# The delta-rule loop of the third block: how k, v and b are turned into token order

## The chip, the cores and the metric

One core of one Trainium2 chip runs the whole program. The metric is the device time of one execution in microseconds (us). The kernel before has a median of 4004.79 us over three runs.

## The reference, cut to what matters

Three blocks follow each other on x of shape (1, 1024, 1024). The change is in the third one, in its delta-rule scan over 8 heads of 64 (two heads side by side on the 128 partitions, four such pairs):

```python
def wkv7_scan(r, w, k, v, a, b):
    B, S, H, Dh = r.shape
    def step(state, inp):
        r_t, w_t, k_t, v_t, a_t, b_t = inp
        sa = jnp.einsum('bhij,bhj->bhi', state, a_t)
        state = (state * w_t[:, :, None, :] + sa[..., None] * b_t[:, :, None, :]
                 + v_t[..., None] * k_t[:, :, None, :])
        return state, jnp.einsum('bhij,bhj->bhi', state, r_t)
    ...
    state0 = jnp.zeros((B, H, Dh, Dh), jnp.float32)
    _, y = lax.scan(step, state0, xs)
    return jnp.moveaxis(y, 0, 1)
```

All of it is float32.

## The kernel before, in words

The kernel is one straight-line program for each engine, and engines wait for each other's counted steps (`rw_pe`, `rw_act`, `rw_dve` for TensorE, ScalarE and VectorE in this loop). The scan is done in chunks of L = 64 tokens, NCH = 16 of them. Data lie transposed, with channels on partitions and tokens along the free axis: r and a (in ABC), k_, v_ and b_, each as four blocks q of 128 channels, which are two heads of 64. `both_heads` (L3966) does a 64x64 matmul for each of the two heads, one on each half of the array; with crossed=True the result goes to the other half of the partitions, and such a pair uses the two quadrants of the array that the straight pair leaves free.

An iteration i of the loop (L3991 on TensorE, L4477 on ScalarE, L4787 on VectorE) works on three chunks: `now` c = i, `ahead` c1 = i + 1 and `far` c2 = i + 2. For the far chunk it makes the products of b and k with r and a (b_gram, k_gram), which VectorE masks into rb_ab and rk_ak, and begins the inverse of the triangular matrix by levels (x1, inv1, x2, inv2). For the chunk ahead it goes on with levels 3 to 5 and begins the output (begun). For the chunk now it reads the state (x_raw), turns that (x_in), solves (u), updates the state (state) and adds to the output (out). A level is: TensorE `level_x`, VectorE copy (L4780), TensorE `level_inv`, ScalarE copy (L4474), VectorE transposition (L4785).

The state update and begun need k, v and b with tokens on partitions: k_tok, v_tok3, b_tok. These come from `turned` (L3984): for each q and each half a 64x64 matmul with the identity, crossed, into the bank of another step: v beside level x2 into U_BANK, k beside x5 into STATE_BANK, b beside the last transposed inverse into TURN_BANK. ScalarE copies each of the three from its bank with one 128x256 activation (L4503, L4505, L4513). Each operand has two slots, by chunk modulo 2. x_in uses the same helper.

The order on each engine is the order in the text of the loop; the names in `rolling(...)` (L3404 to L3413) repeat it, so that a step's count is known. The pool brings the attention half of the mixer input back into C, where b_ lies (L3662), as soon as b is no longer read (L3659); TensorE needs it after the loop, behind `means(0)`.

## Time and profile before

| what | us |
|---|---|
| median of 3 runs | 4004.79 (3998.0 to 4005.99) |
| the profiled execution | 3997.29, span 3995.5 |
| TensorE busy | 3879.9 (97%) |
| VectorE busy | 2044.8 (51%) |
| ScalarE busy | 864.2 (22%) |
| the loop | from 2923 to 3109 in the span |

Times in the rows are microseconds from the start of the span unless they are marked ns. PE is TensorE's matmuls, PEld its weight loads, DVE is VectorE, ACT ScalarE, POOL GpSimd. A float32 matmul of the kind in this loop leaves two matmul records and two weight loads. A matmul's end is modelled: its length holds the way through the array, so matmuls that follow each other overlap in the records. "issue" is idle time for which the profile shows no releaser.

### The profile page before, as it was taken

Reading aid. Unit: us, or ns where it says so; the run is one execution under the profiler, and the core shown is the slowest. Engines: PE = TensorE matmul, PEld = TensorE weight load, DVE = VectorE, ACT = ScalarE, POOL = GpSimd, SP = SyncE. Lnnn points to the kernel's source line nnn. Section 1 sums busy time; section 2 is a strip of 40 time slices with the busy share of each in tenths; the row PEclk is TensorE's granted clock in tenths of the full one; section 3 lists DMA queues with packets and bytes.
Section 4 is the critical chain, followed back from the end, with each engine's and each line's share of the span. In section 5 each row is a group of like instructions: output and inputs, shape, how many; then the busy total and the mean of one; then the engine's idle time right before and its main releaser. Section 6 shows DMA issues by size and latency. Waiting matters only on the chain.

```text
span 3995.5 us, 47409 instructions
## 1 busy us (share of the span) xinstructions
PE 3879.9 (97%) x19044; PEld 2222.3 (56%) x19044; DVE 2044.8 (51%) x3450; ACT 864.2 (22%) x1662; POOL 1204.4 (30%) x952
## 2 busy tenths in 40 slices
PE   8999999999999999999999999999988999999999
PEld 4465444756664446665444444564467448888444
DVE  3657375636453423333599753353545547667311
ACT  3124110202011213221233221363133110110000
POOL 3313063635450210012165313000010137887310
PEclk9999999999999999999999999999999999999999
DMA  5421114434331220000101012101110121122321
GB/s 220 172 105 48 32 50 163 153 122 157 135 114 48 85 89 19 19 16 32 42 32 42 32 53 84 53 12 56 39 49 4 64 95 64 64 95 79 116 75 36
DMA packets 86289, 296.51 MB, mean 74 GB/s; under 512 B 10104, under 2 KB 13816, under 8 KB 81208
## 3 DMA queue, kind: packets, MB, share of 16 engines
q1 hardware_dynamic: 79368, 245.99, 17.7%
q0 software_dynamic: 6704, 47.49, 3.2%
q8 instruction: 153, 2.51, 0.3%
q14 instruction: 64, 0.52, 0.0%
HBM read 250.07 MB, written 41.24 MB: 73 GB/s over the span
## 4 chain that ended last, share of the span: by engine, by line
PE 82%; DVE 6%; issue 2%; ACT 2%; POOL 1%; DMA 1%; DVEq 0%; SPq 0%; ACTq 0%; POOLq 0%
PE bank L730 20%; PE bank L186 20%; PE bank L4219 8%; PE bank L1586 5%; PE bank L4282 4%; PE bank L3969 3%; PE bank L2612 2%; PE bank L4293 2%; PE bank L2701 1%; PE bank L2671 1%; PE bank L504 1%; PE bank L2655 1%; PE bank L3853 1%; PE bank L3837 1%; PE bank L2692 1%
## 5 line engine op out<-in xcount | busy, mean ns | idle before, releaser
L186 PE MATMUL bank<-H,ring 128*128 128x512 f32 x1600 | 696.2, 595 | 3.4 <-DVE H L663 1.8
L186 PEld LDWEIGHTS bank<-H,ring 128*128 128x128 f32 x1600 | 303.3, 191 | 385.9 <-issue 381.2
L730 PE MATMUL bank<-ABC,ring 128*128 128x512 f32 x568 | 250.2, 593 | 4.5 <-DVE ABC L2364 2.6
L3199 DVE SCALAR_TENSOR_TENSOR bank<-ABC,params,bank 128x1024 f32<-128x1024 f32 x184 | 237.3, 1290 | 8.4 <-DVE ABC L3176 0.5
L730 PEld LDWEIGHTS bank<-ABC,ring 128*128 128x128 f32 x568 | 107.4, 190 | 139.8 <-issue 136.3
L186 PE MATMUL bank<-ABC,ring 128*128 128x512 f32 x368 | 163.9, 596 | 0.7 <-DVE ABC L2366 0.7
L2556 POOL TENSOR_TENSOR ABC<-ABC 128x1024 f32<-128x1024 f32 x48 | 113.3, 2361 | 106.0 <-ACT ABC L2941 100.3
L730 PE MATMUL bank<-H,ring 128*128 128x512 f32 x320 | 140.9, 593 | 0.8 <-ACT ABC L2843 0.8
L3969 PE MATMUL bank<-H 64*64 64x64 f32 x3808 | 116.6, 227 | 22.3 <-issue 11.2
L3969 PEld LDWEIGHTS bank<-H 64*64 64x64 f32 x3808 | 103.3, 135 | 36.3 <-issue 15.7
L4994 DVE TENSOR_TENSOR ABC<-ABC,bank 128x256 f32<-128x256 f32 x216 | 85.1, 417 | 70.9 <-ACT ABC L4558 32.0
L186 PEld LDWEIGHTS bank<-ABC,ring 128*128 128x128 f32 x368 | 68.1, 190 | 86.7 <-issue 84.4
L730 PE MATMUL bank<-ABC,kept 128*128 128x512 f32 x256 | 112.0, 593 | 1.9 <-DVE ABC L2305 1.9
L730 PE MATMUL bank<-ABC,X 128*128 128x512 f32 x248 | 107.7, 592 | 0.0
L730 PEld LDWEIGHTS bank<-H,ring 128*128 128x128 f32 x320 | 60.6, 190 | 77.5 <-issue 77.5
L4558 ACT ACTIVATE ABC<-bank 128x256 f32<-128x256 f32 x63 | 24.2, 384 | 340.4 <-PE bank L4219 340.4
L730 PE MATMUL bank<-ABC 128*128 128x512 f32 x224 | 97.6, 592 | 0.0
L2612 PE MATMUL bank<-ABC,ring 128*128 128x512 f32 x208 | 94.2, 593 | 0.8 <-DVEq L3061 0.8
L3074 DVE CUSTOM_DVE_ANT_0 H<-bank,kept 128x1024 f32<-128x1024 f32 (+3 forms) x64 | 45.9, 755 | 86.4 <-PE bank L2655 86.4
L2531 POOL DMA_DIRECT2D H<-ABC x8 | 4.1, 514 | 283.2 <-DVE ABC L3095 268.2
L730 PEld LDWEIGHTS bank<-ABC,kept 128*128 128x128 f32 x256 | 48.4, 190 | 64.2 <-issue 59.8
L4293 PE MATMUL bank<-ABC,ring 128*128 128x512 f32 x192 | 83.7, 592 | 0.0
(940 smaller groups left out, 7728.1 us busy)
## 6 DMA issues: line engine op xcount, KB each, us to landing
ABC<-wide_kept SPq DMA_DIRECT2D x126, 256.0 KB, 2.9
ABC<-in_ada SPq DMA_DIRECT2D x48, 512.0 KB, 5.4
ring<-in_gu SPq DMA_DIRECT2D x42, 512.0 KB, 5.0
ring<-in_down SPq DMA_DIRECT2D x32, 512.0 KB, 4.7
ring<-in_up SPq DMA_DIRECT2D x26, 512.0 KB, 4.5
ring<-in_conv_in SPq DMA_DIRECT2D x24, 512.0 KB, 4.1
ring<-in_ffn SPq DMA_DIRECT2D x16, 704.0 KB, 5.3
c_kept<-ABC SPq DMA_DIRECT2D x9, 1024.0 KB, 6.6
```

The lines of the kernel that those rows point to most:

```text
L186: mm = nc.tensor.matmul(bank[:, 2 * (m % 2) + h, :], ring[:, s % RING, k * P:(k + 1) * P], rhs(k)[:, h * HALF:(h + 1) * HALF], start=(k == ...
L730: mm = nc.tensor.matmul(S.bank(j, slot), lhs[:, k * P:(k + 1) * P], rhs[:, k, :], start=start and k == 0, stop=(k == 3), skip_group_check= ...
L1586: mm = nc.tensor.matmul(wide_bank(n, slot), lhs[:, k * P:(k + 1) * P], operand[:, k, :], start=(name not in ("q3", "q4") and k == 0), stop ...
L2556: nc.gpsimd.tensor_tensor(C[:, c, :], C[:, c, :], conv_parts[k % 2], ALU.add).then_inc(*conv_pool.did(f"tap{k}"))
L2612: mm = nc.tensor.matmul(bank[:, b + h, :], tile_of(hd, first + k), A[:, src + k, h * HALF:(h + 1) * HALF], start=(k == 0), stop=(k == n - 1))
L3074: nc.vector.tensor_tensor_reduce(p_exp(n)[:, 0:(b + 1) * P], score_bank(n)[:, 0:(b + 1) * P], causal_row[:, (NT - 1 - b) * P:], 1.0, 3e38, ...
L3199: nc.vector.scalar_tensor_tensor(conv_rows(c), conv_us[c % 4][:, k:k + SEQ], conv_tap(c, k), conv_rows(c), ALU.mult, ALU.add).then_inc(*co ...
L3969: mm = nc.tensor.matmul(bank[to, b, q * width + at:q * width + at + rhs.free_size()], lhs[rows], rhs[rows], start=start and (q == 0 or sto ...
L4219: mm = nc.tensor.matmul(deep_bank(n, slot), lhs[:, k * P:(k + 1) * P], operand[:, k, :], start=(name not in ("q3", "q4") and k == 0), stop ...
L4282: mm = nc.tensor.matmul(bank[:, down_bank[b], :], lhs[:, k * P:(k + 1) * P], rhs[:, k, :], start=start and k == 0, stop=stop and k == 7, s ...
L4293: mm = nc.tensor.matmul(bank[:, down_bank[b], :], ring[:, down_tile(j, m, part) % RING, k * P:(k + 1) * P], half_of(ABC, 11 * part + k, h) ...
L4994: nc.vector.tensor_tensor(deep_to(n)[:, m, h * 256:(h + 1) * 256], one, two, ALU.add).then_inc(*deep_dve.did(f"{name}_{n}"))
```

## The change

The 24 small turns per chunk (8 each for v, k and b) are replaced, in every second iteration, by 12 transpositions of the full array: `two_chunks_turned` takes 128 channels by 128 tokens (two chunks) and puts them into one bank, tokens on partitions, four q side by side. In the result the first chunk lies on partitions 0 to 63 and the second on 64 to 127, and both heads of a pair side by side; the loop wants each chunk with its two heads on opposite halves. So ScalarE brings them there (`token_rows`) with four copies of 64 partitions by 256 for each operand, 12 in every second iteration in place of 3 in each. The transpositions stand after u and use the banks of b_gram and k_gram (after VectorE has read them) and TURN_BANK. Each operand has three slots instead of two, by chunk modulo 3. TensorE waits for the last copy of b (btok) before x_raw and b_gram of the next iteration and before begun; the waits for vtok, ktok and sum go. The pool's wait for b's last turn becomes one for the last b_gram. x_in is turned as before, with its matmuls written out.

```diff
@@ -3386,8 +3386,9 @@
...
             rb_ab, rk_ak = [wide(at) for at in (0, 2, 4)], [wide(at) for at in (6, 8)]
-            v_tok3, k_tok, b_tok, inv, inv_t = (slots[at:at + 2] for at in (10, 12, 14, 16, 18))
-            x_lev, state, u_, x_raw, w0 = [None] + slots[20:25], slots[25], slots[26], slots[27], slots[28]
+            v_tok3, k_tok, b_tok = (slots[at:at + 3] for at in (10, 13, 16))
+            inv, inv_t = (slots[at:at + 2] for at in (19, 21))
+            x_lev, state, u_, x_raw, w0 = [None] + slots[23:28], slots[28], slots[29], slots[30], slots[31]
             x_in = u_
@@ -3400,14 +3401,15 @@
...
                 return " ".join(f"{what}{i + lead}" for i in range(-2, NCH) for what, lead in plan
-                                if 0 <= i + lead < NCH - (what in ("sum", "state")))
+                                if 0 <= i + lead < NCH - (what in ("sum", "state"))
+                                and not (what in ("v_turn", "k_turn", "b_turn", "vtok", "ktok", "btok") and (i + lead) % 2))
             rw_pe = steps("rwkv_tensor", rolling(
-                ("x_raw", 0), ("b_gram", 2), ("x3_", 1), ("k_gram", 2), ("x_in", 0), ("inv3_", 1), ("x1_", 2), ("u", 0), ("x4_", 1),
-                ("inv1_", 2), ("state", 0), ("inv4_", 1), ("out", 0), ("x2_", 2), ("v_turn", 2), ("x5_", 1),
-                ("k_turn", 2), ("inv2_", 2), ("begun", 1), ("inv_t5_", 1), ("b_turn", 2)))
+                ("x_raw", 0), ("b_gram", 2), ("x3_", 1), ("k_gram", 2), ("x_in", 0), ("inv3_", 1), ("x1_", 2), ("u", 0), ("v_turn", 2), ("k_turn", 2), ("b_turn", 2),
+                ("x4_", 1), ("inv1_", 2), ("state", 0), ("inv4_", 1), ("out", 0), ("x2_", 2), ("x5_", 1),
+                ("inv2_", 2), ("begun", 1), ("inv_t5_", 1)))
             rw_act = steps("rwkv_scalar", "eye " + rolling(
                 ("x_raw", 0), ("x_in", 0), ("inv3_", 1), ("u", 0), ("inv1_", 2), ("inv4_", 1), ("out", 0), ("vtok", 2), ("ktok", 2),
-                ("inv2_", 2), ("inv_t5_", 1), ("btok", 2)))
+                ("btok", 2), ("inv2_", 2), ("inv_t5_", 1)))
             rw_dve = steps("rwkv_vector", rolling(
@@ -3656,7 +3658,7 @@
...
                 nc.gpsimd.tensor_tensor(bonus[:, m, :], bonus[:, m, :], v_[:, m, :], ALU.mult).then_inc(*prep_pool.did(f"bonus{m}"))
-            pool.wait_ge(*rw_pe.after(0, f"b_turn{NCH - 1}"))
+            pool.wait_ge(*rw_pe.after(0, f"b_gram{NCH - 1}"))
             pool.wait_ge(mix_spilled, 16)
@@ -3981,12 +3983,10 @@
...
 
-            def turned(q, b, src, name):
-                for rows in halves:
-                    mm = nc.tensor.matmul(bank[halves[1 - halves.index(rows)], b, q * L:(q + 1) * L], src[rows], ident[rows, rows],
-                                          start=True, stop=True, skip_group_check=True)
-                if q == 3:
-                    mm.then_inc(*rw_pe.did(name))
+            def two_chunks_turned(b, t, c, name):
+                for q in range(4):
+                    mm = nc.tensor.transpose(bank[:, b, q * P:(q + 1) * P], t[:, q, c * L:(c + 2) * L], ident[:, :])
+                mm.then_inc(*rw_pe.did(name))
 
@@ -3996,6 +3996,8 @@
...
                     pe.wait_ge(*rw_dve.after(0, f"state{c - 1}"))
+                if ahead:
+                    pe.wait_ge(*rw_act.after(0, f"btok{c1 - c1 % 2}"))
                 for q in range(4):
@@ -4018,32 +4020,35 @@
...
                 if now:
-                    if ahead:
-                        pe.wait_ge(*rw_act.after(0, f"btok{c1}"))
                     pe.wait_ge(*rw_act.after(0, f"x_raw{c}"))
                     for q in range(4):
-                        turned(q, TURN_BANK, x_raw[:, q, :], f"x_in{c}")
+                        for rows in halves:
+                            mm = nc.tensor.matmul(bank[halves[1 - halves.index(rows)], TURN_BANK, q * L:(q + 1) * L], x_raw[rows, q, :],
+                                                  ident[rows, rows], start=True, stop=True, skip_group_check=True)
+                    mm.then_inc(*rw_pe.did(f"x_in{c}"))
                 if ahead:
...
                     pe.wait_ge(*rw_dve.after(0, f"x3_{c1}"))
-                    if carried:
-                        pe.wait_ge(*rw_act.after(0, f"ktok{c1}"))
                     for q in range(4):
...
                         if carried:
-                            both_heads(q, STATE_BANK, k_tok[c % 2][:, q, :], v_tok3[c % 2][:, q, :], crossed=True, stop=False)
+                            both_heads(q, STATE_BANK, k_tok[c % 3][:, q, :], v_tok3[c % 3][:, q, :], crossed=True, stop=False)
                 if far:
...
                 if now:
-                    if ahead:
-                        pe.wait_ge(*rw_act.after(0, f"vtok{c1}"))
                     pe.wait_ge(*rw_act.after(0, f"inv_t5_{c}"))
...
                     mm.then_inc(*rw_pe.did(f"u{c}"))
+                if far and c2 % 2 == 0:
+                    pe.wait_ge(*rw_dve.after(0, f"rb_ab{c2}"))
+                    two_chunks_turned(B_GRAM_BANK, v_, c2, f"v_turn{c2}")
+                    pe.wait_ge(*rw_dve.after(0, f"rk_ak{c2}"))
+                    two_chunks_turned(K_GRAM_BANK, k_, c2, f"k_turn{c2}")
+                    two_chunks_turned(TURN_BANK, b_, c2, f"b_turn{c2}")
                 if ahead:
@@ -4056,7 +4061,7 @@
...
                     if carried:
-                        mm = both_heads(q, STATE_BANK, b_tok[c % 2][:, q, :], u_[:, q, :], crossed=True, start=False)
+                        mm = both_heads(q, STATE_BANK, b_tok[c % 3][:, q, :], u_[:, q, :], crossed=True, start=False)
                         if q == 3:
@@ -4073,21 +4078,15 @@
...
                         level_x(q, 2, c2)
-                        turned(q, U_BANK, v_[:, q, chunk3(c2)], f"v_turn{c2}")
-                    if now:
-                        pe.wait_ge(*rw_dve.after(0, f"sum{c}"))
                 if ahead:
                     pe.wait_ge(*rw_act.after(0, f"inv4_{c1}"))
-                for q in range(4):
-                    if ahead:
+                    for q in range(4):
                         level_x(q, 5, c1)
-                    if far:
-                        turned(q, STATE_BANK, k_[:, q, chunk3(c2)], f"k_turn{c2}")
                 if far:
...
                 if ahead:
-                    pe.wait_ge(*rw_act.after(0, f"vtok{c1}"))
+                    pe.wait_ge(*rw_act.after(0, f"btok{c1 - c1 % 2}"))
                     pe.wait_ge(*rw_dve.after(0, f"rk_ak{c1}"))
@@ -4095,19 +4094,15 @@
...
                     if ahead:
-                        mm = both_heads(q, OUT_BANK, v_tok3[c1 % 2][:, q, :], rk_ak[c1 % 2][:, q, :, :], width=2 * L, crossed=True, stop=False)
+                        mm = both_heads(q, OUT_BANK, v_tok3[c1 % 3][:, q, :], rk_ak[c1 % 2][:, q, :, :], width=2 * L, crossed=True, stop=False)
                         if q == 3:
...
                     pe.wait_ge(*rw_dve.after(0, f"x5_{c1}"))
-                for q in range(4):
-                    if ahead:
+                    for q in range(4):
                         mm = both_heads(q, HIGH_BANK, x_lev[5][:, q, :], inv_t[c1 % 2][:, q, :])
-                        if q == 3:
-                            mm.then_inc(*rw_pe.did(f"inv_t5_{c1}"))
-                    if far:
-                        turned(q, TURN_BANK, b_[:, q, chunk3(c2)], f"b_turn{c2}")
+                    mm.then_inc(*rw_pe.did(f"inv_t5_{c1}"))
 
@@ -4474,6 +4469,13 @@
...
 
+            def token_rows(t, b, c, name):
+                for odd in range(2):
+                    for e in range(2):
+                        last = nc.scalar.activation(t[(c + odd) % 3][64 * (1 - e):64 * (1 - e) + 64],
+                                                    bank_pairs(b)[64 * odd:64 * odd + 64, :, e, :], ACT.Identity)
+                last.then_inc(*rw_act.did(name))
+
             for i in range(-2, NCH):
@@ -4499,18 +4501,20 @@
...
                 if far:
-                    act.wait_ge(*rw_pe.after(0, f"v_turn{c2}"))
-                    nc.scalar.activation(v_tok3[c2 % 2], bank_q(U_BANK), ACT.Identity).then_inc(*rw_act.did(f"vtok{c2}"))
-                    act.wait_ge(*rw_pe.after(0, f"k_turn{c2}"))
-                    nc.scalar.activation(k_tok[c2 % 2], bank_q(STATE_BANK), ACT.Identity).then_inc(*rw_act.did(f"ktok{c2}"))
+                    if c2 % 2 == 0:
+                        act.wait_ge(*rw_pe.after(0, f"v_turn{c2}"))
+                        token_rows(v_tok3, B_GRAM_BANK, c2, f"vtok{c2}")
+                        act.wait_ge(*rw_pe.after(0, f"k_turn{c2}"))
+                        token_rows(k_tok, K_GRAM_BANK, c2, f"ktok{c2}")
+                        act.wait_ge(*rw_pe.after(0, f"b_turn{c2}"))
+                        if now:
+                            act.wait_ge(*rw_pe.after(0, f"state{c}"))
+                        token_rows(b_tok, TURN_BANK, c2, f"btok{c2}")
                     act.wait_ge(*rw_dve.after(0, f"inv_t1_{c2}"))
...
                     nc.scalar.activation(inv_t[c1 % 2], bank_q(HIGH_BANK), ACT.Identity).then_inc(*rw_act.did(f"inv_t5_{c1}"))
-                if far:
-                    act.wait_ge(*rw_pe.after(0, f"b_turn{c2}"))
-                    nc.scalar.activation(b_tok[c2 % 2], bank_q(TURN_BANK), ACT.Identity).then_inc(*rw_act.did(f"btok{c2}"))
             for h in range(2):
```

## Rows read from the trace of the kernel before

**Rows 1.** The page: busy time by engine, and the loop's costliest group.
```profile
PE 3879.9 (97%) x19044; PEld 2222.3 (56%) x19044; DVE 2044.8 (51%) x3450; ACT 864.2 (22%) x1662; POOL 1204.4 (30%) x952
...
L3969 PE MATMUL bank<-H 64*64 64x64 f32 x3808 | 116.6, 227 | 22.3 <-issue 11.2
```

**Rows 2.** Busy time by stretch: its length, then each engine's busy us, clock, DMA.
```profile
core 0: us, PE busy (x) PEld busy (x) DVE busy (x) ACT busy (x) POOL busy (x), PEclk, DMA share, GB/s
2923.00:2934.70 11.70, 8.23 (x192) 7.45 (x192) 5.22 (x13) 3.76 (x11) 2.10 (x4) 0.85 0.61 218
...
2948.40:3095.20 146.80, 117.61 (x4665) 106.96 (x4665) 84.25 (x200) 57.12 (x158) 3.07 (x2) 1.00 0.02 4
```

**Rows 3.** Groups of matmuls, 2948.4 to 3095.2: busy, mean ns, idle before, releasers.
```profile
L3969 PE MATMUL bank<-H 64*64 64x64 f32 (+1 forms) x3177 | 93.9, 227 | 16.5 <-issue 11.2 <-DVE H L4780 3.2
...
L3986 PE MATMUL bank<-ident,ABC 64*64 64x64 f32 x656 | 28.1, 222 | 6.7 <-issue 6.7
L3969 PE MATMUL bank<-ABC 64*64 64x128 f32 x416 | 27.5, 271 | 3.7 <-issue 3.7
...
L3969 PE MATMUL bank<-ABC,H 64*64 64x128 f32 x208 | 14.8, 272 | 2.5 <-issue 2.5
...
L3986 PE MATMUL bank<-ident,H 64*64 64x64 f32 x208 | 9.0, 218 | 0.5 <-issue 0.5
```

**Rows 4.** Timeline of TensorE: start, length, instruction, in brackets the idle time before.
```profile
3016.93 0.27 PE L3969 MATMUL bank<-H 64*64 64x64 f32 x2 [1.25 <-issue]
...
3020.67 0.27 PE L3969 MATMUL bank<-ABC 64*64 64x128 f32 x1 [0.84 <-issue]
```

**Rows 5.** Busy time by stretch, each cut from one issue stall to the next.
```profile
2989.76:2993.47 3.71, 3.25 (x126) 3.00 (x126) 2.38 (x6) 1.53 (x4) 0.00 (x0) 1.00 0.02 4
...
3016.92:3020.66 3.74, 2.90 (x126) 2.66 (x126) 0.89 (x2) 1.81 (x5) 0.00 (x0) 1.00 0.02 4
...
sum 31.32, PE 25.08 PEld 22.62 DVE 16.93 ACT 12.28 POOL 0.00; mean PE 3.14 PEld 2.83 DVE 2.12 ACT 1.54 POOL 0.00
```

**Rows 6.** DMA queues, 2948.4 to 3095.2: packets, MB, share of 16 engines.
```profile
q8 instruction: 37, 0.61, 1.7%
```

**Rows 7.** Timeline of TensorE: turns alone and beside a level, and an iteration's head.
```profile
2942.78 0.72 PE L3986 MATMUL bank<-ident,H 64*64 64x64 f32 x16
...
3049.41 0.27 PE L3986 MATMUL bank<-ident,ABC 64*64 64x64 f32 x2
...
3049.86 0.23 PE L3986 MATMUL bank<-ident,ABC 64*64 64x64 f32 x2
...
3052.10 0.21 PE L3986 MATMUL bank<-ident,ABC 64*64 64x64 f32 x1 [0.61 <-issue]
...
3052.38 0.28 PE L3969 MATMUL bank<-ABC,H 64*64 64x128 f32 x2
```

**Rows 8.** Transpositions in the attention stage: eight in a row, and all (ns min/median/max).
```profile
2573.02 1.09 PE L3853 MATMUL bank<-ident,X 128*128 128x128 f32 x8
...
L3853 PE MATMUL bank<-ident,X x288: 272/273/331, 2558.5 to 2687.8; 128*128 128x128 f32 x144
```

**Rows 9.** Timeline of ScalarE: the copies of out, of v, and of inv2.
```profile
3049.14 0.38 ACT L4499 ACTIVATE ABC<-bank 128x256 f32<-128x256 f32 x1
3049.41 0.39 ACT L4503 ACTIVATE H<-bank 128x256 f32<-128x256 f32 x1
...
3051.19 0.38 ACT L4474 ACTIVATE H<-bank 128x256 f32<-128x256 f32 x1 [0.63 <-PE bank L3969]
```

**Rows 10.** Groups of ScalarE by form: copies from a bank, 64 and 128 partitions.
```profile
L1705 ACT ACTIVATE ABC<-bank,params 64x512 f32<-64x512 f32 x2 | 1.4, 682 | 6.4 <-PE bank L1383 6.3
...
L4417 ACT ACTIVATE norm_room<-bank 128x512 f32<-128x512 f32 x28 | 16.6, 598 | 154.0 <-PE bank L186 140.3 <-DVE norm_room L4669 13.6
```

**Rows 11.** Timeline after the loop: TensorE's means, and the pool after its last fetch.
```profile
3108.80 5.37 PE L4119 MATMUL bank<-ABC,norm_room 128*128 128x512 f32 x8 [0.58 <-ACT ABC L4499]
...
3113.80 1.27 POOL L717 TENSOR_TENSOR ABC<-ring 128x512 f32<-128x512 f32 x1 [3.54 <-DMA ABC<-attention_kept]
```

**Rows 12.** Busy time by stretch: one in the attention stage.
```profile
2600.00:2620.00 20.00, 18.89 (x182) 12.84 (x181) 12.89 (x43) 15.12 (x39) 1.04 (x2) 1.00 0.14 53
```

## The prediction

> **What bounds the kernel now.** I read the page first. TensorE is busy 97% of the span, and the loop that the change touches is a small part of it: its 64x64 matmuls are 116.6 us of busy time [rows 1]. Then I cut the loop into stretches. It runs from 2923 us to 3108.8 us, about 186 us or 4.6% of the span, and its steady part is 2948.4 to 3095.2: 146.8 us, in which TensorE is busy 117.6, VectorE 84.3 and ScalarE 57.1 [rows 2]. So nothing is full there, and 29 us of TensorE's time is idle. The groups of that stretch say what ended the idle time: of the matmul groups, "issue" stands for 11.2 + 6.7 + 3.7 + 2.5 + 0.5 = 24.6 us [rows 3], which is time in which TensorE waited for no semaphore. The waits for VectorE and ScalarE are a few microseconds.
>
> What is it waiting for, then? Two rows of the timeline show such stalls, 1.25 us before 3016.93 and 0.84 us before 3020.67 [rows 4], 3.74 us apart. I cut the trace exactly at such stalls: each stretch from one to the next holds 126 matmuls and 126 weight loads, every time, whichever step of the loop it falls in; eight of these gave a mean of 31.32 / 8 = 3.92 us, with TensorE busy 3.14 [rows 5]. A stall that comes after a fixed number of instructions is no wait for data. The DMA view of the steady part has almost no traffic but a queue for instructions: 37 packets with 0.61 MB, 16 KB each [rows 6], one per 146.8 / 37 = 3.97 us, and 9330 recorded instructions (4665 matmuls, 4665 weight loads [rows 2]) / 37 = 252 per packet. I read this as: TensorE's instructions come in blocks with 252 recorded ones in each, a block comes every 3.97 us at the quickest that this loop sees, and work that would take 3.1 to 3.3 us per block (the busy 3.14 of rows 5, or 3.97 less the stall of 24.6 / 37 = 0.66) is stretched to 3.97. The loop is bound by the number of TensorE's instructions, not by what they compute.
>
> **The change part by part.** By the code a steady iteration issues 22 groups of 8 matmuls. The 8 turns of x_in, 16 records, show that each is two records [rows 7], with a weight load each: 22 x 8 x 4 = 704 instructions, 704 / 252 = 2.79 blocks, 11.1 us; a pair of iterations takes 5.59 blocks, 22.2 us. The steady part holds 9330 / 704 = 13.25 iterations, 6.63 pairs.
>
> *The turns that go.* Per chunk 3 x 8 small turns of four instructions each: 96 instructions, 192 per pair. In array time they were free: the two halves of a turn are crossed and run between the two straight halves of the level's matmul; eight turns beside eight level matmuls start from 3049.41 to 3049.86, 0.45 us [rows 7], and the eight turns of x_in with nothing beside them take 0.72 less the 0.22 of the last one, 0.50 us [rows 7]. Taking them away saves no array time; level_x and the transposed inverse keep their 0.45. It saves instructions only.
>
> *The transpositions that come.* 12 per pair, 128x128, f32. Eight like them in the attention stage take 1.09 us, first start to last end, one record each, each 0.27 long [rows 8]: (1.09 - 0.27) / 7 = 0.117, a little over 0.11 apart. Twelve cost 12 x 0.11 = 1.3 us of TensorE's time that nothing runs beside, and 24 instructions. They stand where TensorE would wait about 0.2 us for ScalarE's copy of u: the copy is 0.38 long [rows 9] with its signals either side, x4 covers 0.45 of it. I take 1.1 us per pair net, bounds 0.9 and 2.6 (two records per transposition, as the matmuls here have). The waits for rb_ab and rk_ak in front of them should be over: both products come early in VectorE's order.
>
> *Blocks.* Per pair 1408 - 192 + 24 = 1240 instructions, 4.92 blocks for 5.59. At 3.97 each: 19.5 us, 2.65 less than before.
>
> The Trainium skill, "Runtime: NRT & Kernel Launch", section "Instruction fetch mechanics", says that instructions come in 16 KiB blocks of 256 and that crossing a boundary costs one DMA bump, "mostly hidden". The trace agrees with the size of a block (252 recorded ones and a few waits) and not with the hiding (1.25 and 0.84 us, rows 4). If the hiding held, fewer instructions would bring nothing; that is the slower rival below.
>
> *ScalarE.* Per pair it had 6 copies of 128x256; now there are 12 of 64x256, all in the even iteration, between the copy of out and inv2. A copy from a bank with 64 partitions is not shorter than one with 128: 64x512 takes 682 ns, 128x512 takes 598 [rows 10]. So each takes as long as now, and successive ones start 0.27 us apart (3049.14, 3049.41, rows 9). Were half a copy half the price, they would cost 1.6 us; I take the row. From the copy at 3049.41, twelve end at 3049.41 + 11 x 0.27 + 0.38 = 3052.8. Behind them on ScalarE stand inv2 (now started at 3051.19), the transposed inverse and x_raw. What decides is the new wait on TensorE at the head of the next iteration: btok must be done before x_raw and b_gram. TensorE came there at 3052.38, with a stall of 0.61 on the way (the row at 3052.10) [rows 7]. So the wait is 0.4 us if a block boundary has fallen in the tail, and about 1.1 if not; I take 0.9 per pair, bounds 0 and 2. inv2 and the transposed inverse are then ready before x3 needs them, since x_raw with b_gram takes about 0.9 us.
>
> *Sum per pair.* Blocks 19.5. The transpositions add 1.1 to one block and the wait 0.9 to another. Each block now has more work: 3.14 to 3.31 x 5.59 / 4.92 = 3.6 to 3.75, so 0.2 to 0.4 of slack below 3.97; I let 0.35 of each extra vanish there: + 0.75 + 0.55. Blocks are uneven, and with so little slack some of the other three run over: + 0.3. 19.5 + 1.3 + 0.3 = 21.1 against 22.2: some 1.05 less; x 6.63 = -7.0 us.
>
> *The start.* In the first iteration nothing hides the twelve copies (3.4 us); ScalarE is busy 3.76 of 11.7 us there and TensorE 8.23 [rows 2], so part falls into idle time: +1.5, bounds 0 and 3.4.
>
> *The end.* The pool's fetch of the attention rows into b's place waits for b_gram instead of b_turn, and starts some 9 us sooner. Its last part landed when the pool went on at 3113.80, and TensorE was busy from 3108.80 for 5.37 us with the means before it needs it [rows 11]: nothing gained. The other edits (three slots per operand, waits for sum, vtok and ktok that go) cost nothing; the waits that go were over.
>
> Sum: -7.0 + 1.5 = -5.5 us on the profiled execution (3997.29 us, span 3995.5), which lies 7.5 below the median of its kernel. From the median: 4004.79 - 5.5 = 3999.3.
>
> **The rivals.**
>
> *A, the pace alone (faster).* If the copies finish before TensorE arrives and the transpositions fit in the slack, a pair is 4.92 x 3.97 = 19.5: -2.65 x 6.63 + 1.5 = -16 us, 3989. For it: every stretch looked at was paced by blocks. Against it: the slack is thinner than the two extras.
>
> *B, slower.* The stall is a toll at each boundary that doesn't shrink when a block has more work. Then a pair is work 3.31 x 5.59 = 18.5, + 1.1 + 1.1 for the transpositions and the wait in full, + 4.92 x 0.66 = 3.2 of tolls: 23.9, 1.75 more (22.2 before); x 6.63 + 1.5 = +13 us, 4018. It decides where the blocks saved (0.67 x 0.66 = 0.44 us per pair) are worth less than 2.2. For it: ScalarE's twelve copies are in one run, in front of two that TensorE needs. Against it: stretches of unequal work take nearly equal times, 3.71 with 3.25 busy and 3.74 with 2.90 busy [rows 5].
> By the skill's "mostly hidden" (the section named above) there would not even be a toll to save, and the price would be 2.2 x 6.63 + 1.5 = +16 us.
>
> *C, the clock.* The granted clock is 1.00 in the steady part and 0.85 in the first 11.7 us, where TensorE is busy 8.23 [rows 2]. If the wait and the transpositions brought it to the lower level (1.2 GHz) for 2 us in each pair, that is about +13 us on the forecast, 4013. Against it: the attention stage with its transpositions has 1.00 [rows 12].
> The Trainium skill, "TensorE: Matmul & The Clock Gate", Part 4, says that transpositions don't count as busy for the gate; the trace disagrees as far as it shows (1.00 among them).
>
> *D, it doesn't do what it says:* a transposition of two records costs 1.3 us and 12 instructions more, about +8 on the forecast, 4008.
>
> **How the numbers follow.** Forecast 0.5, A 0.25, B 0.15, C and D 0.1 together. What this measurement can tell from no change is 0.2%, 8 us: faster means below 3996.8, slower above 4012.8. The forecast's own range is 3989 to 4006; a third of it is below 3996.8. Faster: 0.17 + 0.22 = 0.39; slower: 0.02 + 0.11 + 0.05 = 0.18; same: 0.43. The range takes in A and most of B, with the 8 us over which the runs before differ: 3985 to 4014.
>
> **What would show it.** After: 252 recorded TensorE instructions between issue stalls as before, 32 or 33 instruction packets where there were 37, 3.9 to 4.2 us apart; issue idle of some 12 us in place of 24.6; pairs of iterations of unequal length, the even one longer by 1.5 to 2; twelve copies 0.27 apart; a wait of TensorE for the last copy of b of 0.4 to 1.1 us, 7 times; the loop at 180 us. Wrong if the packets come quicker than 3.7 us, if the wait for b exceeds 2 us, or if the stalls stay as long as they are.

## The result and the profile after

The changed kernel takes 4016.43 us (median of 5 runs, 4010.7 to 4023.6) where the kernel before, run beside it, takes 3999.39 (5 runs, 3997.6 to 4006.0): a ratio of 1.0037 with an interval of 1.0026 to 1.0048, some 15 us slower (the two medians lie 17.0 apart). The forecast was 3999.3 with a range to 4014, 5.5 us faster than the kernel before. It is wrong in size and in sign.

The profiled execution has a span of 4016.7 us (before 3995.5). Its page, against [rows 1]: 672 matmuls fewer, TensorE busy 20 us longer.

```profile
span 4016.7 us, 46092 instructions
...
PE 3899.6 (97%) x18372; PEld 2242.1 (56%) x18372; DVE 2044.9 (51%) x3450; ACT 883.5 (22%) x1710; POOL 1203.9 (30%) x952
...
L3971 PE MATMUL bank<-H 64*64 64x64 f32 x3808 | 116.0, 235 | 11.8 <-DVE H L4784 7.5
```

I measure the loop from its first matmul to the first of the means behind it. Before, 2923.19 to 3108.80: 185.6 us. After, 2927.48 to 3131.70: 204.2. So +18.6 us stand inside the loop, and what follows it is 1.7 shorter (886.7, now 885.0). What stands ahead of the loop is untouched by the change; between the profiles of all kernels of this study its end moves by 18 us (2920.6 to 2938.4), so below I compare loop lengths of profiles, and medians for the verdicts. A loop length is that of one execution. Against the kernel before, the loop and what follows it together differ by what the ratio gives, within 3 us, in all kernels that have a ratio but two (whole copies: -18.2 by the profile, -14.0 by the ratio; a quarter of the transpositions: -22.0 and -14.8), so a difference of 2 or 3 us between two loops says little.

The groups of TensorE and ScalarE, 2952.5 to 3103 us, six pairs of iterations (busy, mean ns of one, idle before, releasers):

```profile
L3971 PE MATMUL bank<-H 64*64 64x64 f32 (+1 forms) x3082 | 89.4, 233 | 8.0 <-DVE H L4784 5.9 <-issue 1.3
...
L4475 ACT ACTIVATE H<-bank 64x256 f32<-64x256 f32 x77 | 29.1, 378 | 1.2
...
L3971 PE MATMUL bank<-ABC,H 64*64 64x128 f32 x192 | 16.6, 324 | 18.2 <-ACT H L4475 18.2
...
L3988 PE MATMUL bank<-ident,ABC 128*128 128x128 f32 x84 | 10.7, 277 | 0.0
```

Against [rows 3], the issue stalls have all but gone (24.6 us there, 1.3 here), and one new wait stands in their place: 18.2 us for ScalarE's L4475, the copies that bring the transposed chunks to their half. The waits by releaser, same stretch (total, times, longest):

```profile
PE bank L3971 <- ACT H L4475: 18.2, 6, 3.0
```

One queue packet of instructions now comes every 150.5 / 31 = 4.86 us (3.97 in [rows 6]), so their pace no longer binds:

```profile
q8 instruction: 31, 0.51, 1.4%
```

The timeline of ScalarE in one even iteration (start, length, instruction): twelve copies take 4.69 us, one every 0.39. By 3010.97 nothing else has had a turn.

```profile
3005.86 0.38 ACT L4501 ACTIVATE ABC<-bank 128x256 f32<-128x256 f32 x1
3006.26 4.69 ACT L4475 ACTIVATE H<-bank 64x256 f32<-64x256 f32 x12
3010.97 0.38 ACT L4469 ACTIVATE H<-bank 128x256 f32<-128x256 f32 x1
3011.25 0.38 ACT L4517 ACTIVATE H<-bank 128x256 f32<-128x256 f32 x1
```

TensorE stands at the head of the next iteration meanwhile, for 3.03 us, in every pair (in the first iterations, before the first x_raw, 2.71). Its last work before the wait and its first behind it, in the same iteration; then the wait at the start; then a group behind another of the waits, and one that follows it:

```profile
3006.86 1.19 PE L3971 MATMUL bank<-H 64*64 64x64 f32 x48 [0.17 <-DVE H L4784]
3011.09 0.33 PE L3971 MATMUL bank<-ABC,H 64*64 64x128 f32 x2 [3.03 <-ACT H L4475]
...
2939.08 1.33 PE L3971 MATMUL bank<-ABC 64*64 64x128 f32 x10 [2.71 <-ACT H L4475]
...
2986.74 0.48 PE L3971 MATMUL bank<-ABC,H 64*64 64x128 f32 x2 [3.03 <-ACT H L4475]
...
2986.97 0.45 PE L3971 MATMUL bank<-ABC,H 64*64 64x128 f32 x2
```

The last two take 0.45 to 0.48 us each, where [rows 7] has 0.28. The granted clock says why. The windows of the 4 us behind each of the seven heads, single microseconds around the first, and the 6 us around the end of the wait at the start (length, busy us of PE, PEld, DVE, ACT, POOL, then the clock):

```profile
2962.60:2966.60 4.00, 4.00 (x78) 4.00 (x82) 2.17 (x6) 0.87 (x3) 0.00 (x0) 0.50 0.02 6
2986.80:2990.80 4.00, 4.00 (x72) 4.00 (x74) 2.02 (x5) 0.86 (x3) 0.00 (x0) 0.50 0.02 4
3011.20:3015.20 4.00, 3.74 (x141) 3.63 (x141) 2.94 (x7) 1.58 (x5) 0.00 (x0) 1.00 0.01 4
3034.40:3038.40 4.00, 4.00 (x78) 4.00 (x82) 2.19 (x6) 0.85 (x3) 0.00 (x0) 0.50 0.02 4
3058.40:3062.40 4.00, 3.87 (x72) 3.90 (x74) 1.99 (x5) 1.04 (x3) 0.00 (x0) 0.50 0.02 4
3082.50:3086.50 4.00, 3.30 (x125) 3.23 (x127) 2.72 (x6) 1.80 (x6) 0.00 (x0) 1.00 0.02 4
3106.10:3110.10 4.00, 4.00 (x78) 4.00 (x82) 2.17 (x5) 0.88 (x3) 0.59 (x1) 0.50 0.12 15
...
2961.00:2962.00 1.00, 0.00 (x0) 0.00 (x0) 0.00 (x0) 0.98 (x3) 0.00 (x0) 0.81 0.00 0
2962.00:2963.00 1.00, 0.45 (x8) 0.48 (x12) 0.16 (x1) 0.96 (x4) 0.00 (x0) 0.50 0.00 0
...
2967.00:2968.00 1.00, 1.00 (x42) 1.00 (x38) 0.24 (x1) 0.51 (x2) 0.00 (x0) 0.50 0.00 0
2968.00:2969.00 1.00, 1.00 (x34) 1.00 (x32) 0.71 (x2) 0.26 (x1) 0.00 (x0) 0.78 0.07 16
...
2938.00:2944.00 6.00, 4.68 (x67) 4.31 (x69) 2.82 (x6) 1.38 (x4) 0.78 (x2) 0.50 0.47 119
```

TensorE falls to the lower of its two levels (1.2 GHz, 0.50) some 2 us into the wait and stays there until about 2968.4, nearly 6 us into the work. It does so in five heads of the seven, the last among them, and at the start as well; 4 us of work behind those five hold 72 to 78 matmul records instead of 125 to 141. At the two other heads the wait is the same 3.03 us and the clock stays at 1.00.

From one x_raw (the start of ScalarE's copy of it) to that two iterations on, the first four pairs with the lower level take 24.2, 24.2, 24.5 and 24.0 us, the two without 23.1 and 22.9, the last, with the lower level and an issue stall of 1.34 us at 3118.83, 26.4; together 169.3, where the same 14 periods before took 154.8. The start, to the first x_raw, grew from 18.9 to 22.9.

### The profile page after: what moved, and what is told of

Same layout as the page of the kernel before. It is cut to its first block, busy times and chain, and to the rows that moved or that the text cites. A ratio compares the mean times of both kernels' runs of the same rounds, so it can differ in the third digit from the quotient of the medians.

```text
span 4016.7 us, 46092 instructions
## 1 busy us (share of the span) xinstructions
PE 3899.6 (97%) x18372; PEld 2242.1 (56%) x18372; DVE 2044.9 (51%) x3450; ACT 883.5 (22%) x1710; POOL 1203.9 (30%) x952
## 4 chain that ended last, share of the span: by engine, by line
PE 81%; DVE 6%; ACT 2%; issue 2%; POOL 1%; DMA 1%; DVEq 0%; SPq 0%; ACTq 0%; POOLq 0%
PE bank L730 20%; PE bank L186 20%; PE bank L4214 8%; PE bank L1586 5%; PE bank L4277 4%; PE bank L3971 3%; PE bank L2612 2%; PE bank L4288 2%; PE bank L2701 1%; PE bank L2671 1%; PE bank L504 1%; PE bank L3855 1%; PE bank L2655 1%; PE bank L3839 1%; PE bank L2692 1%
## 5 line engine op out<-in xcount | busy, mean ns | idle before, releaser
L3971 PEld LDWEIGHTS bank<-H 64*64 64x64 f32 x3808 | 104.9, 142 | 22.1 <-DVE H L4784 11.8
L4562 ACT ACTIVATE ABC<-bank 128x256 f32<-128x256 f32 x63 | 24.1, 383 | 340.4 <-PE bank L4214 340.4
```

Of the source, the lines that this page charges most:

```text
L3971: mm = nc.tensor.matmul(bank[to, b, q * width + at:q * width + at + rhs.free_size()], lhs[rows], rhs[rows], start=start and (q == 0 or sto ...
```

## The experiments

Theory W: ScalarE's run of twelve copies, longer than reckoned, is the whole loss, by the wait and by the clock that falls behind it. Rivals: B (a toll per block and dear transpositions), and a lasting price of the transpositions or of the banks they use. Runs measured together share the runs of the kernel before; its median beside them was 4002.2 us (the first four experiments), 4000.8 (the next four), 4003.9 (the four after) and 3999.7 (the last).

### The copies spread over the iteration

```diff
-                ("x_raw", 0), ("x_in", 0), ("inv3_", 1), ("u", 0), ("inv1_", 2), ("inv4_", 1), ("out", 0), ("vtok", 2), ("ktok", 2),
+                ("x_raw", 0), ("x_in", 0), ("inv3_", 1), ("u", 0), ("vtok", 2), ("inv1_", 2), ("ktok", 2), ("inv4_", 1), ("out", 0),
```
and the copies' lines moved likewise.


> The changed kernel with one thing moved: ScalarE makes the four copies of v behind the copy of u and the four of k behind the copy of inv1; only the four of b stay behind out. TensorE's program is the changed kernel's. Theory 1 (the twelve copies in one run hold TensorE at the head of the next iteration, 3 us in each pair, and the clock falls behind that wait): the wait at the head falls from 3.0 to under 1 us, the granted clock is 1.00 in the whole steady part, the loop goes from 204 us to 186 to 192. Against the kernel before: 0 to +6 us. The copies of k may hold up inv4's by up to 1 us. Theory 2 (the full-array transpositions themselves cost the time and lower the clock): the clock stays near 0.91, the loop stays over 198 us, +10 us or more.

Measured: 3994.43 us, ratio 0.9981 (0.9973 to 0.9990); loop 177.7. That is Theory 1, and more than it hoped for (186 to 192). Each run of four is a third of the old one, in the timeline of ScalarE:

```profile
3035.48 1.55 ACT L4475 ACTIVATE H<-bank 64x256 f32<-64x256 f32 x4 [0.19 <-PE bank L3988]
...
3037.91 1.55 ACT L4475 ACTIVATE H<-bank 64x256 f32<-64x256 f32 x4
...
3040.17 1.55 ACT L4475 ACTIVATE H<-bank 64x256 f32<-64x256 f32 x4
```

Same instructions, 26.5 us less in the loop, and the clock near full, 2955 to 3085:

```profile
2955.00:3085.00 130.00, 112.03 (x3817) 102.95 (x3819) 78.43 (x186) 70.14 (x190) 1.37 (x1) 0.99 0.02 4
```

So the loss is in the order of the copies, not in their number or in the transpositions.

### Half as many copies, each of all 128 partitions

```diff
-                    for e in range(2):
-                        last = nc.scalar.activation(t[(c + odd) % 3][64 * (1 - e):64 * (1 - e) + 64],
-                                                    bank_pairs(b)[64 * odd:64 * odd + 64, :, e, :], ACT.Identity)
+                    last = nc.scalar.activation(t[(c + odd) % 3], bank_pairs(b)[:, :, odd, :], ACT.Identity, scale=0.0)
```


> The changed kernel with six copies of 128x256 (scaled by 1e-6 so that values stay finite) in place of twelve of 64x256: the heads aren't brought to their halves, and k, v and b count for next to nothing in the result. TensorE's program is unchanged. Theory 1 (the run of copies): six copies at 0.28 end about 2.1 us behind out, before TensorE comes to the head of the next iteration, so no wait, clock 1.00, the loop at 177 to 183 us, 4 to 9 us under the kernel before; this is the gain of the fewer instructions less the transpositions. Theory 2 (the transpositions): loop over 195, clock near 0.91.

The scale in the kernel is 0.0, as in the lines above, and not 1e-6: k, v and b are left out of the result altogether.

Measured: 3986.80, ratio 0.9965 (0.9953 to 0.9978); loop 169.1, below the 177 to 183 expected, pairs of about 19.9 us. This is rival A's time: all twelve transpositions are in it, and the clock is at its full level:

```profile
2955.00:3085.00 130.00, 118.45 (x4076) 108.37 (x4078) 83.79 (x199) 55.03 (x162) 5.71 (x4) 1.00 0.03 8
```

### The kernel before with b's turns issued twice

```diff
+                        for rows in halves:
+                            nc.tensor.matmul(bank[halves[1 - halves.index(rows)], TURN_BANK, q * L:(q + 1) * L],
+                                             b_[rows, q, chunk3(c2)], ident[rows, rows], start=True, stop=True, skip_group_check=True)
```


> The kernel before with the eight turns of b issued twice, the same result into the same place: 32 instructions of TensorE more in each iteration, in quadrants of the array that are free there, nothing that anyone waits for. If instructions come at 252 per 3.97 us and that is the pace: 32 / 252 x 3.97 = 0.5 us per iteration, x 16 = +8 us (6 to 9). If the stalls between blocks are a toll of 0.66 us at each: 2 blocks more, +1.3 us. If crossing a block costs nothing: the array time of eight more turns, which the two free quadrants take in at least in part, 0 to 0.45 us per iteration, 0 to +7, with no stall gone up.

Measured: 4009.36, ratio 1.0013 (1.0004 to 1.0022); loop 192.7, 7.1 us longer. The DMA queues, 2948.4 to 3103, and the first and the last of the b turns of one iteration, in order of time:

```profile
q8 instruction: 39, 0.64, 1.8%
...
3053.75 0.22 PE L4111 MATMUL bank<-ident,ABC 64*64 64x64 f32 x2
...
3054.63 0.22 PE L3986 MATMUL bank<-ident,ABC 64*64 64x64 f32 x1
```

154.6 / 39 = 3.96 us per packet: more instructions come at the same pace, and the time is the one that the pace gives. But this run doesn't single the pace out. The added turns were not free in the array: sixteen turns beside the level's matmuls take 0.88 us from the first start to the last (3053.75 to 3054.63), where eight take 0.45 [rows 7]. That is 0.43 us more in each of 16 iterations, 6.9 of the 7.1 us, and the issue idle of the stretch is what it was (24.1 us here, 24.6 before). Array time alone, the third case of the expectation, explains the run as well.

### The kernel before with its copies in three forms

```diff
-                    nc.scalar.activation(v_tok3[c2 % 2], bank_q(U_BANK), ACT.Identity).then_inc(*rw_act.did(f"vtok{c2}"))
+                    nc.scalar.activation(v_tok3[c2 % 2][0:64], bank_q(U_BANK)[0:64], ACT.Identity)
+                    nc.scalar.activation(v_tok3[c2 % 2][64:128], bank_q(U_BANK)[64:128], ACT.Identity).then_inc(*rw_act.did(f"vtok{c2}"))
...
+                    nc.scalar.activation(k_tok[c2 % 2][64:128], bank_q(STATE_BANK)[0:64], ACT.Identity)
...
+                    nc.scalar.activation(b_tok[c2 % 2][:, 0:2], bank_q(TURN_BANK)[:, 0:2], ACT.Identity)
...
```


> For reading how far apart ScalarE's copies from a bank start. The kernel before with each of its three copies per chunk in two: v as two of 64x256 that stay on their partitions, k as two of 64x256 that change the half (so k's heads are swapped in the result), b as two of 128x128. Copies of 128x256 that nothing waits between start 0.27 to 0.28 apart in the kernel before, the twelve in the changed kernel 0.39. If 64 partitions as such are slow: v and k pairs 0.39. If it is the change of the half: v 0.27, k 0.39. If it is two copies from one bank or into one tile: all three pairs have no overlap, b's too (its start to start is then its full length, about 0.26, and not 0.15).

One execution: 4005.25, loop 186.1. ScalarE's timeline:

```profile
3047.24 0.38 ACT L4503 ACTIVATE H<-bank 64x256 f32<-64x256 f32 x1
3047.63 0.38 ACT L4504 ACTIVATE H<-bank 64x256 f32<-64x256 f32 x1
3048.03 0.38 ACT L4506 ACTIVATE H<-bank 64x256 f32<-64x256 f32 x1
3048.42 0.38 ACT L4507 ACTIVATE H<-bank 64x256 f32<-64x256 f32 x1
...
3050.62 0.38 ACT L4512 ACTIVATE H<-bank 128x256 f32<-128x256 f32 x1
3050.90 0.27 ACT L4515 ACTIVATE H<-bank 128x128 f32<-128x128 f32 x1
3051.05 0.28 ACT L4516 ACTIVATE H<-bank 128x128 f32<-128x128 f32 x1
```

Copies with all partitions overlap: 0.28 from start to start for one of 0.38 long, 0.15 for one of 0.27. A copy with 64 partitions is as long as a full one and overlaps nothing: 0.39 after 0.38. It makes no difference whether it moves to the other half (L4506) or not (L4503).

### The wait filled with matmuls

```diff
+                if now and c1 < NCH and c1 % 2 == 0:
+                    for _ in range(3):
+                        nc.tensor.matmul(bank[:, U_BANK, :], ident[:, :], ABC[:, 0, 0:512], start=True, stop=True, skip_group_check=True)
```


> The changed kernel with three matmuls of 128x512 that nobody reads, issued by TensorE into U_BANK at the head of the iterations where it waits 3 us for the last copy of b: the wait stays, TensorE is busy in it. If the granted clock of 0.5 that follows the wait in five of the seven pairs comes of the idle time and costs by itself, the clock is 1.00 through the steady part, the pairs that had it lose 1 to 1.5 us, the loop is 6 to 9 us shorter than the changed kernel's 204, and the kernel is 6 to 9 us slower than the one before. If the slower clock lies in the shadow of other waits, the loop stays within 2 us of 204.

Measured: 4007.33, ratio 1.0015 (1.0006 to 1.0024); loop 192.5, that is 11.7 less than the changed kernel with more work in it. Windows, 2955 to 3095:

```profile
2955.00:3095.00 140.00, 131.26 (x3905) 110.26 (x3904) 77.88 (x187) 70.18 (x192) 0.59 (x1) 1.00 0.02 6
```

The wait for ScalarE is the same; only TensorE isn't idle in it, the clock stays at 1.00 (0.91 in the changed kernel, 2950.5 to 3101) and pairs take 22.3 us. So by these two profiles 11.7 of the 18.6 us hang on the idle time's effect on TensorE, and by the ratios (1.0037 and 1.0015) some 9; the wait without that effect would have about broken even in the pairs (22.1 before). The pairs without the lower level in the trace after are 1.2 us shorter than the first four with it; five such heads are 6 us, and that much can be laid to the clock. The filled kernel gains more than these: its pairs are 0.7 shorter than even those two. Each of those two has 0.4 us of issue stalls where the filled kernel's have 0.2 or none; the rest I can't assign.

### Twelve copies of all partitions, half as wide

```diff
-                        last = nc.scalar.activation(t[(c + odd) % 3][64 * (1 - e):64 * (1 - e) + 64],
-                                                    bank_pairs(b)[64 * odd:64 * odd + 64, :, e, :], ACT.Identity)
+                        last = nc.scalar.activation(t[(c + odd) % 3][:, 2 * e:2 * e + 2],
+                                                    bank_pairs(b)[:, 2 * e:2 * e + 2, odd, :], ACT.Identity, scale=1e-6)
```


> The changed kernel with twelve copies of 128x128 in place of twelve of 64x256: as many copies and as many elements, all 128 partitions (heads not brought to their halves, values scaled by 1e-6 to stay finite). If copies of 64 partitions don't overlap and those of 128 do, these start 0.15 apart, the run takes 1.9 us and not 4.7, no wait is left at the head, and the loop is that of the six whole copies (169) within 2 us. If the number of copies is what costs, the run takes over 3.5 us and the loop is over 190.

Measured: 3987.50, ratio 0.9965 (0.9951 to 0.9978); loop 173.2. In ScalarE's timeline the same number of copies, at the same place, moving the same elements:

```profile
3019.66 2.16 ACT L4475 ACTIVATE H<-bank 128x128 f32<-128x128 f32 x12
```

2.16 us where the form of the change took 4.69: the form (with the values scaled down) turns 15 us slower into some 14 us faster by the ratio. The loop is 4 us longer than that of the six whole copies where 2 were allowed for, and a wait of 0.35 us is left at the heads.

### A quarter of the transpositions

```diff
-                for q in range(4):
-                    mm = nc.tensor.transpose(bank[:, b, q * P:(q + 1) * P], t[:, q, c * L:(c + 2) * L], ident[:, :])
+                mm = nc.tensor.transpose(bank[:, b, 0:P], t[:, 0, c * L:(c + 2) * L], ident[:, :])
```
It has six whole copies (scale=1e-20) as well.


> The six-whole-copies kernel (scale 1e-20) with 3 of the 12 transpositions per pair left, one per operand: 9 less. If the transpositions stand in TensorE's path with 0.11 us each, a pair is shorter by 9 x 0.11 = 1.0 us less what now shows as a wait for u (0.2): 0.8 x 8 = 5 to 8 us off the loop's 169. If they lie in waits and in the slack of the instruction blocks, 0 to 3 us.

Measured: 3987.90, ratio 0.9963 (0.9950 to 0.9975); loop 165.3, 3.8 less than with all twelve; by the medians nothing. 3.8 / 8 pairs = 0.47 us for nine transpositions, of which the array needs about 1.0: half of their price or more was hidden. This kernel's loop is the one that agrees least with its ratio, so all that is shown is that nine transpositions cost between nothing and 0.5 us a pair.

### The copies in ScalarE's idle places

```diff
-                ("x_raw", 0), ("x_in", 0), ("inv3_", 1), ("u", 0), ("inv1_", 2), ("inv4_", 1), ("out", 0), ("vtok", 2), ("ktok", 2),
-                ("btok", 2), ("inv2_", 2), ("inv_t5_", 1)))
+                ("x_raw", 0), ("x_in", 0), ("inv3_", 1), ("u", 0), ("vtok", 2), ("inv1_", 2), ("inv4_", 1), ("out", 0), ("ktok", 2),
+                ("inv2_", 2), ("inv_t5_", 1), ("btok", 2)))
...
-                    pe.wait_ge(*rw_act.after(0, f"btok{c1 - c1 % 2}"))
+                    pe.wait_ge(*rw_act.after(0, f"vtok{c1 - c1 % 2}"))
...
+                    pe.wait_ge(*rw_act.after(0, f"ktok{c1 - c1 % 2}"))
...
+                        pe.wait_ge(*rw_act.after(0, f"btok{c1 - c1 % 2}"))
```
k's first two copies stand behind inv1, its other two behind out; b's first two ahead of inv2, its other two behind inv_t5. The head waits for v alone, k_gram for k, x_in for b.


> A version meant to be the fastest: the changed kernel with ScalarE's copies put where it is idle (four of v behind u, two of k behind inv1, two of k and two of b behind out, two of b behind the transposed inverse), and TensorE's waits split: vtok before b_gram and begun, ktok before k_gram, btok before x_in. Against the first spreading (loop 177.7) the copies of b no longer stand before inv2 in full and x_raw waits for none: loop 172 to 176, clock 1.00, 9 to 13 us under the kernel before. If it is not the copies' place that still costs, it stays at 177.7.

Measured: 3992.93, ratio 0.9978 (0.9969 to 0.9988); loop 177.4, no better than the plain spread and outside the 172 to 176 hoped for. The waits for copies are gone; one issue stall stands in the last full pair, and the order cost more than its parts said.

```profile
3084.88 1.41 PE L3971 MATMUL bank<-H 64*64 64x64 f32 x43 [2.30 <-issue]
```

### The split waits alone

Only the four lines of waits in the diff above, with the twelve copies where the change has them.


> The changed kernel with only the wait at the head split: vtok before b_gram and begun, ktok before k_gram, btok before x_in; ScalarE's order with its run of twelve copies is kept. If it is ScalarE's order that holds TensorE, the idle time moves from the head to x3, which needs inv2 from ScalarE behind the run: in sum 2 us or more per pair stay, the loop is 195 to 203. If it is the place of the wait, the loop falls to 186 or below.

Measured: 4010.93, ratio 1.0021 (1.0013 to 1.0030); loop 195.3. The waits, 2950 to 3100 (total, times, longest):

```profile
PE bank L3971 <- ACT H L4520: 14.1, 6, 2.6
```

L4520 is the copy of inv_t5, which stands behind the twelve. TensorE passes the head and waits for that copy before x3 instead, 2.4 us on average. The split takes back 8.9 of the 18.6 us (6 by the ratios), and the clock of 2952.5 to 3103 is 0.96 where the changed kernel has 0.91; the rest stays with ScalarE's order.

### The kernel before without most of its turns

```diff
-                        turned(q, U_BANK, v_[:, q, chunk3(c2)], f"v_turn{c2}")
+                        if q == 3:
+                            turned(q, U_BANK, v_[:, q, chunk3(c2)], f"v_turn{c2}")
```
and so for k and b, with their copies at scale=1e-20.


> The kernel before with 18 of the 24 small turns per chunk left out (those of q 0 to 2; the copies stay, scaled by 1e-20), nothing added: 72 instructions of TensorE less per iteration, which lay beside others in free quadrants. By the pace of instructions 72 / 252 x 3.97 = 1.1 us per iteration less until the waits for the other engines set the end (some 9.5 to 10 us a period): 12 to 20 us off the loop's 186. If instructions cost nothing: 0 to 3 us.

Measured: 3995.89, ratio 0.9979 (0.9971 to 0.9988); loop 178.7, only 6.9 less where 12 to 20 were expected. A miss. The window and the DMA queue of the stretch of [rows 2]:

```profile
2948.40:3095.20 146.80, 124.00 (x4449) 112.34 (x4447) 91.15 (x213) 59.91 (x167) 10.37 (x6) 0.99 0.04 11
...
q8 instruction: 34, 0.56, 1.6%
```

A packet per 4.32 us, and TensorE still waits for "issue": 12.4 us in 19 places, 2955 to 3085. 72 instructions less per iteration make pairs of 632 x 2 / 8896 x 146.8 = 20.9 us where the pace alone gives 632 x 2 / 252 x 3.97 = 19.9. So 3.97 us per block is not a fixed period that fewer instructions simply divide. But instructions do cost time: these turns took no array time of their own (TensorE is busy 124.0 us in 8896 / 632 = 14.1 iterations, 8.8 each; before 117.6 in 13.25, 8.9), and leaving them out brings 6.9 us by the loop and 8.4 by the ratio, where 0 to 3 were expected if instructions cost nothing. In the fourteen periods of the seven pairs it is 10.6 us (144.2 for 154.8); 3.1 are lost behind them, where an issue stall of 1.47 stands at 3108.28. The issue idle falls from 24.6 to 13.5 us in a stretch of the same length. Why the stalls stay here and are all but gone in the kernels with transpositions is open.

### The pool's fetch later, and the transpositions apart

To the kernel with the copies in ScalarE's idle places, one after the other:

```diff
-            pool.wait_ge(*rw_pe.after(0, f"b_gram{NCH - 1}"))
+            pool.wait_ge(*rw_pe.after(0, f"inv_t5_{NCH - 1}"))
```


> The version of e8_fit with the pool's wait before it brings the attention half back moved behind the last far iteration (the last inv_t5, where nothing but the chunk now is left) and not at the last b_gram. In e8_fit a stall of 2.5 us for instructions stood at 3084.8 us, about where that transfer begins. If the transfer holds up a block of instructions, the last two far periods fall from 22.6 to about 20.5 us and the loop from 177.4 to 174 to 176, and the means after the loop may wait for the transfer, which ends later. If not, the loop stays.

Measured: 4002.42, ratio 1.0001 (0.9992 to 1.0010); loop 176.1, but 896.9 behind it where the same kernel with the early fetch has 887.6. The stall before 3084.88 has become one of 1.20, and the last pair takes 20.9 us and not 22.6; but TensorE then waits 9 us behind the loop for the rows that come late:

```profile
3084.54 1.66 PE L3971 MATMUL bank<-H 64*64 64x64 f32 x67 [1.20 <-issue]
...
3114.63 1.22 PE L4122 MATMUL bank<-ABC,ring 128*128 128x512 f32 x1 [8.98 <-DMA ABC<-attention_kept]
```

```diff
-                ... ("u", 0), ("v_turn", 2), ("k_turn", 2), ("b_turn", 2), ("x4_", 1), ("inv1_", 2), ("state", 0), ("inv4_", 1), ...
+                ("x_in", 0), ("v_turn", 2), ("inv3_", 1), ("x1_", 2), ("u", 0), ("k_turn", 2),
+                ("x4_", 1), ("inv1_", 2), ("state", 0), ("b_turn", 2), ("inv4_", 1), ...
```


> As e11_late, with the transpositions in three places where TensorE waits for VectorE's or ScalarE's copies: v before inv3, k behind u, b before inv4. Each group is 0.44 us, the waits there are 0.15 to 0.35: 0.5 us per pair less, 3 to 5 us off the loop of e11_late. If the pace of instructions sets the end by then, 0 to 1 us.

Measured: 3998.78, ratio 0.9987 (0.9978 to 0.9995); loop 173.4, 896.6 behind it. 2.7 us less in the loop than with the transpositions in one place, a little under the 3 to 5 expected.

### The best of both

The same, with the pool's fetch at b_gram as in the change.


> The version of e12_gaps with the pool's wait where the changed kernel has it (b_gram of the last chunk). e11_late and e12_gaps lost behind the loop what they gained in it (896.9 and 896.5 us from the means to the end, 884.9 in the changed kernel), since the attention half came back late. If the transpositions' place is worth the 2.7 us that the loop of e12_gaps was shorter than that of e11_late, the loop here is 173 to 176 (e8_fit 177.4) and the time 10 to 14 us under the kernel before. If it was chance, it is that of e8_fit: -8 us, 0.9978.

Measured: 3985.21 (6 runs, 3981.1 to 3990.9) beside 3999.65, ratio 0.9965 (0.9952 to 0.9978); loop 169.7, below the 173 to 176 expected. It computes all that the changed kernel does, with its copies and transpositions, some 14 us below the kernel before, and by the two ratios (0.9965 and 1.0037) about 29 below the change: it beats both. Its window, 2955 to 3085, has 121 us of TensorE's work in 130 and a clock of 0.99:

```profile
2955.00:3085.00 130.00, 120.94 (x4044) 109.06 (x4039) 80.54 (x195) 69.36 (x190) 2.18 (x4) 0.99 0.06 18
```

## Why the prediction was wrong

*The bound of the kernel before: right in kind, its price not shown.* The supply of instructions does cost time: 72 fewer per iteration, without array time of their own, bring 6.9 us of loop, 10.6 in its fourteen full periods. The price of 3.97 us per 252 would have given 18 in the loop and 16 in those periods, so it is too high for instructions taken away. For added ones it fits (32 more cost 0.44 us per iteration, against 32 / 252 x 3.97 = 0.50 by [rows 6]), but their array time fits as well. The change took instructions away and the packets fell to 31 in the stretch, at 4.86 us each; the forecast had 32 or 33 at 3.9 to 4.2.

*The turns and the transpositions: right in kind.* Each transposition is one record, of 277 ns here and 273 in [rows 8], so rival D is out. Nine of them cost at most 0.5 us a pair; 1.1 was taken for twelve. Rival A's loop, with all twelve, exists: the whole copies give 169.1 and a ratio of 0.9965, -14 us where A said -16.

*The failed step: the wait at the head, 0.9 us per pair forecast, 3.03 measured.* "Successive ones start 0.27 us apart (3049.14, 3049.41, rows 9)" was read from two copies with 128 partitions and put on copies with 64. Of these none overlaps its neighbour: 11 x 0.27 + 0.38 = 3.35 became 4.69, 1.34 us more. The comparison in [rows 10] was about the length of one copy, and that did hold (0.38); it says nothing on spacing. The rest can be read from the rows around 3011.09. The first copy starts 0.40 behind the copy of out (0.27 in rows 9), and TensorE goes on 0.14 behind the last one: together 0.27 more, against a forecast that lets TensorE go on at the end of the last copy. And TensorE's last matmuls end at 3006.86 + 1.19 = 3008.05, 2.19 behind the start of the copy of out, where rows 7 and 9 have 3.24; 0.61 of these 1.05 us is the issue stall that is gone. By rows 7 and 9 as they stood the wait would have been 3052.76 - 3052.38 = 0.38; the 0.9 had thus let TensorE come 0.52 sooner, and 0.53 was missing. 0.9 + 1.34 + 0.27 + 0.53 = 3.04. My upper bound for the wait was 2: it had no row of such a copy repeated behind it. "Wrong if the wait for b exceeds 2 us" is what came.

*The step not taken: the clock, rival C.* I set it at 2 us per pair, +13 on the forecast and 4013, and it shared a chance of 0.1 with D. The working was off as well: it took each microsecond at the lower level as a whole one lost, and the trace after has 6.8 us at that level, 5.9 of them in work, for 1.2 us of a pair. It came in five heads of seven and at the start. The filled wait takes 11.7 us back, 9 by the ratios. My argument against it used the attention stage [rows 12], where TensorE is busy 18.9 of 20 us: that speaks of transpositions in a busy engine, and not of an engine idle for 3 us. The window of the kernel before with a clock of 0.85 and TensorE busy 8.23 of 11.7 [rows 2] stood in the text, and was the row to weigh. And C hangs on the wait: a mis-sized wait moved both terms, so the two errors weren't independent, as my chances had them.

The Trainium skill, "TensorE: Matmul & The Clock Gate", Part 4, says that transpositions don't count as busy for the gate. No run here shows that: with all twelve per pair and no long wait the clock is 1.00.

*Rival B came near in time (4018) and is wrong in mechanism.* It laid the loss to a toll per block; the issue stalls are 1.3 us of the stretch, and moving only the copies brings the loop down by 26.5. That its time is near is luck.

*The start: +1.5 forecast (bounds 0 to 3.4), +4.0 measured.* The same run of copies stands there, 4.68 long, with TensorE idle 2.71 at the end of it and the clock at 0.50 from 2938 to 2944.

*The end: "nothing gained", and the 1.7 us behind the loop are the clock's.* The first 5 us from the means on, before and after:

```profile
3108.80:3113.80 5.00, 5.00 (x8) 2.02 (x9) 1.84 (x3) 1.26 (x2) 0.53 (x1) 0.66 0.34 110
...
3131.70:3136.70 5.00, 5.00 (x12) 2.36 (x13) 2.77 (x4) 2.46 (x4) 4.74 (x4) 1.00 0.00 0
```

Two kernels with the early fetch whose clock is at the lower level there (twelve narrow copies and the best of both, 886.6 each) take as long as the kernel before; the kernel with most turns left out has the fetch of the kernel before and the full clock there, and 885.0. A fetch one iteration later than that is what costs: 9 us of waiting, which the forecast had no need to price.

The account of the loop: forecast -5.5. The start adds 2.5 to it. The seven pairs, 169.3 - 154.8 = +14.5 where -7.0 was forecast, add 21.5. -5.5 + 2.5 + 21.5 = +18.5, measured +18.6. Of the 21.5 the filled kernel (156.0 for its seven pairs) puts 169.3 - 156.0 = 13.3 on the idle time's effect on TensorE, 3.5 of them in the last pair, and the rest, 8.2, on the longer wait in itself, 1.2 a pair: 2.1 more wait than forecast, less what the transpositions and the uneven blocks cost less. This split rests on one execution of each kernel.

## What to carry to other kernels

Before moving small copies into one run, find in the trace how far apart two of that very shape start: the length of one says nothing on how they overlap, and partitions left empty can cost more than elements saved. When an edit adds a wait on TensorE of a few microseconds, price the clock behind it in the same term, since the matmuls after the wait may run at the lower level for longer than the wait itself. And when an engine's order has room elsewhere, spread such work over its waits first: here the same matmuls and copies in another order, with the waits split to match, were worth 29 us.

## What the runs showed of the hardware

- ScalarE's copies from a bank: 128x256 is 0.38 us long and the next starts 0.28 behind; 128x128 is 0.27 long and the next starts 0.15 to 0.18 behind (twelve in 2.16); 64x256 is 0.38 long and the next starts 0.39 behind.
- TensorE's clock: in a wait of 3.03 us without work it went to the lower level at five of seven heads, at the first of them for 6.8 us (2961.6 to 2968.4), most of which TensorE worked without a pause. At the other two nothing fell behind the same wait. What decides between them stays open.
- The same pairs are faster with three added matmuls of 128x512 in the wait than without them: 22.3 us for 24.2 where the clock had fallen and 23.0 where it hadn't.
- Crossed 64x64 matmuls beside straight ones: eight take the array 0.45 us together with the level's eight, sixteen take 0.88. The first eight are free, the next aren't.
- Small TensorE instructions are not free even where the array has room: 72 recorded ones fewer per iteration took 6.9 us off the loop of 16 iterations, and the "issue" idle fell from 24.6 to 13.5 us in 146.8.
